# Sample softmax one pair ahead, and the last norm beside the last expert block

## The edit

It has three parts. In the sample attention, turning keys and computing scores become two functions; scores of the next pair are issued between the turned probabilities and the values of a pair, ScalarE takes the exponential ahead of copies, and the A values are multiplied in two groups by shape. The caches are loaded with four (near) and two (far) consecutive rows to a partition, and VectorE sorts the bias to match; the loads stand in another order. At the end, `x1` is loaded once all blocks but the last have been added; the last block's sums stay in SBUF, its rows of `x1` are gathered and added, and after all tiles are stored, its normed rows are stored over them by two indirect transfers, one for the prompt and one for the sample. The weighted sums of every block are taken at the head of the next block's step.

```diff
@@ attend, sync
-                for k in range(2):
-                    sp.dma_start(k_cache[:, b % 2, k, :], io["cache_b_k_far"][b][k]).then_inc(k_loaded[b % 2], 16)
+                sp.dma_start(k_cache[:, b % 2, 0:2, :], io["cache_b_k_far"][b]).then_inc(k_loaded[b % 2], 16)
...
+            load_k(0)
+            load_k(1)
+            load_v(0)
+            sp.wait_ge(valued, DUOS)
+            sp.dma_start(va_cache[:, :, :], io["cache_a_v"]).then_inc(va_loaded, 16)
             sp.wait_ge(heads_normed, 2 * QT_N)
...
+            load_w_out(2, 5)
+            load_k(2)
+            load_k(3)
+            load_v(1)
...
+            load_w_out(5, KD)
+            sp.wait_ge(w_out_loaded, 96)
@@ attend, scalar
             for r in range(PAIRS):
-                take_all(act, 0, "ks", 2 * r + 2)
...
                 exp(r, UNITS + r, SK, None)
+                if r:
+                    take_values(r - 1)
+                take_all(act, 0, "ks", 2 * r + 2)
                 take_all(act, 0, "ks", 2 * r + 3)
                 take_all(act, 0, "sout", r - 1)
                 take_all(act, 0, "sprobs", r)
@@ attend, vector
+            dve.wait_ge(turned, groups_of("ka")[-1] + 1)
+            step(nc.vector.tensor_copy(bias_tiles[:, 0:FARK].rearrange("p (k c) -> p k c", k=2),
+                                       bias_sb[:, 0:FARK].rearrange("p (c k) -> p k c", k=2)))
+            step(nc.vector.tensor_copy(bias_tiles[:, FARK:FARK + NEARK].rearrange("p (k c) -> p k c", k=4),
+                                       bias_sb[:, FARK:FARK + NEARK].rearrange("p (c k) -> p k c", k=4)))
+            step(nc.vector.tensor_copy(bias_tiles[:, FARK + NEARK:SK], bias_sb[:, FARK + NEARK:SK]))
             take_keys(1)
@@ attend, tensor
-            for b in range(NB):
-                out = value[1][:, 32 * b:32 * b + 32]
-                cols = slice(32 * (b % 4), 32 * (b % 4) + 32)
-                nc.tensor.matmul(out, va_cache[:, b, :], probsT[:, b // 4, 0, cols], start=True, stop=False)
-                ins = nc.tensor.matmul(out, va_new[:, b, :], probsT[0:NT, b // 4, 1, cols], start=False, stop=True)
+            for old in (True, False):
+                for b in range(NB):
+                    cols = slice(32 * (b % 4), 32 * (b % 4) + 32)
+                    ins = nc.tensor.matmul(value[1][:, 32 * b:32 * b + 32], va_cache[:, b, :] if old else va_new[:, b, :],
+                                           probsT[:, b // 4, 0, cols] if old else probsT[0:NT, b // 4, 1, cols],
+                                           start=old and b == 0, stop=not old and b == NB - 1, skip_group_check=True)
...
             for r in range(PAIRS):
-                keys(r + 1)
+                if r + 1 < PAIRS:
+                    turn_keys(r + 1)
                 if r:
                     turn_values(r - 1)
                 pe.wait_ge(scaled, 2 + r + 1)
...
+                if r + 1 < PAIRS:
+                    sample_scores(r + 1)
                 wait_taken(pe, groups_of("sprobs", r)[-1])
@@ experts, sync
-            total = sp.value_load(ends[0:1, NE:NE + 1], min_val=NE, max_val=MAXB)
-            sp.wait_ge(y_stored, 16 * total)
+            last = sp.value_load(ends[0:1, NE + 1:NE + 2], min_val=NE - 1, max_val=MAXB - 1)
+            sp.wait_ge(y_stored, 16 * last)
@@ experts, gpsimd
+            nc.gpsimd.indirect_dma_start(out=last_x, out_offset=None, in_=io["x1"],
+                                         in_offset=bass.IndirectOffsetOnAxis(ap=out_id[:, :], axis=0)).then_inc(last_gathered, 16)
+            pool.wait_ge(last_number, 1)
+            pool.wait_ge(last_scaled, 1)
+            pool.wait_ge(out_stored, 16 * TT)
+            nc.gpsimd.sem_inc(begun, 1)
+            for rows_of, numbers, n in (("y_prompt", out_id, SEQ), ("y_sample", sample_id, NB * NT)):
+                nc.gpsimd.indirect_dma_start(out=io[rows_of], out_offset=bass.IndirectOffsetOnAxis(ap=numbers[:, :], axis=0),
+                                             in_=y_out[:, :], in_offset=None, bounds_check=n - 1, oob_is_err=False).then_inc(last_stored, 16)
@@ experts, vector
             for t in range(TT):
+                if t == 3:
+                    store_sums(total)
+                    dve.wait_ge(y_act, total)
+                    dve.wait_ge(y_dve, total)
+                    dve.wait_ge(last_gathered, 16)
+                    nc.vector.tensor_tensor(y_out[:, :], y_out[:, :], last_x, ALU.add).then_inc(last_added, 1)
+                norm(t, tokens(t), x1[t][0:tokens(t), :]).then_inc(scaled, 1)
+            norm(TT, P, y_out[:, :]).then_inc(last_scaled, 1)
@@ program
-        io[f"cache_b_{n}_near"] = [rows[b, SEQ // 2:SEQ].rearrange("(k p) c -> p k c", p=P) for b in range(NB)]
+        io[f"cache_b_{n}_far"] = [rows[b, 0:SEQ // 2].rearrange("(a r k) c -> a r k c", r=8, k=2)[:, 0:NT // 2, :, :] for b in range(NB)]
+        io[f"cache_b_{n}_near"] = [rows[b, SEQ // 2:SEQ].rearrange("(p k) c -> p k c", p=P) for b in range(NB)]
```

More of the change, by code:

```diff
@@ L673, in attend @@
         ka_cache = p.sb("ka_cache", [P, NB, P])
+        bias_tiles = ka_cache[:, :, :].rearrange("p b c -> p (b c)")[:, 0:SK]
         kaT_s = p.sb("kaT_s", [P, NB, AK])
@@ L914, in load_v, with load_w_out @@
                 to, loaded = v_place(b)
-                for k in range(2):
-                    sp.dma_start(to[:, k, :], io["cache_b_v_far"][b][k]).then_inc(loaded, 16)
+                sp.dma_start(to[:, 0:2, :], io["cache_b_v_far"][b]).then_inc(loaded, 16)
                 sp.dma_start(to[:, 2:SKT, :], io["cache_b_v_near"][b]).then_inc(loaded, 16)
                 sp.dma_start(v_new[:, b % 4, :], io["b_v_new"][b]).then_inc(loaded, 16)
[L921 to L926, removed]
+            def load_w_out(k0, k1):
+                sp.dma_start(w_out[:, k0:k1, :], io["w_out"][P * k0:P * k1, :].rearrange("(k p) c -> p k c", p=P)).then_inc(w_out_loaded, 16)
+            load_k(0)
[3 more added lines that the diff above has]
+            sp.dma_start(va_cache[:, :, :], io["cache_a_v"]).then_inc(va_loaded, 16)
             sp.wait_ge(heads_normed, 2 * QT_N)
@@ L1013, in _, with take_values @@
             take_all(act, 0, "aprobs")
+            def take_values(r):
+                act.wait_ge(valued, DUOS + 1 + r + 1)
+                if r:
+                    act.wait_ge(turned, groups_of("sout", r - 1)[0] + 1)
+                nc.scalar.activation(values_s[:, :], value[0][:, 0:BW], ACT.Copy).then_inc(values_taken, 1)
             for r in range(PAIRS):
-                take_all(act, 0, "ks", 2 * r + 2)
                 act.wait_ge(biased, UNITS + 2 + r + 1)
@@ L1024, in _ @@
                 take_all(act, 0, "sprobs", r)
[L1025 to L1028, removed]
+            take_values(PAIRS - 1)
             take_all(act, 0, "sout", PAIRS - 1)
@@ L1139, in _ @@
                 dve.wait_ge(exped, UNITS + 2 + (r - 1 if r >= 2 else 0))
-                nc.vector.tensor_tensor_reduce(negs[:, r % 2, 0:SK], score[(r + 1) % 2][:, 0:SK], bias_sb[:, :], -1.0, 0.0 - MASK,
+                nc.vector.tensor_tensor_reduce(negs[:, r % 2, 0:SK], score[(r + 1) % 2][:, 0:SK], bias_tiles, -1.0, 0.0 - MASK,
                                                ALU.add, ALU.min, neg_max[:, col:col + 1]).then_inc(biased, 1)
-                take_keys(2 * r + 2)
                 dve.wait_ge(exped, UNITS + 2 + r + 1)
@@ L1145, in _ @@
                 nc.vector.tensor_scalar(probs[:, r % 2, 0:SK], probs[:, r % 2, 0:SK], recip[:, col:col + 1], None, ALU.mult).then_inc(scaled, 1)
+                take_keys(2 * r + 2)
                 take_keys(2 * r + 3)
@@ L1253, in _, with turn_keys @@
             ins.then_inc(scored, 1)
[L1255 to L1259, removed]
+            def turn_keys(r):
                 if r:
@@ L1262, in keys @@
                 for b in (2 * r, 2 * r + 1):
-                    pe.wait_ge(k_loaded[b % 2], 48 * (r + 1))
+                    pe.wait_ge(k_loaded[b % 2], 32 * (r + 1))
                     for n in groups_of("ks", b):
@@ L1268, in keys, with sample_scores @@
                         ins.then_inc(turned, 1)
+            def sample_scores(r):
+                buf = score[(r + 1) % 2]
                 wait_taken(pe, groups_of("ks", 2 * r + 1)[-1])
@@ L1279, in keys @@
                                 ins.then_inc(scored, 1)
-            keys(0)
+            turn_keys(0)
+            sample_scores(0)
             for x, n in enumerate(groups_of("aprobs")):
@@ L1383, in mix_out @@
         first_slot = p.sb("first_slot", [P, NE])
-        ends_f = p.sb("ends_f", [P, NE + 1])
+        ends_f = p.sb("ends_f", [P, NE + 2])
         slot_i = p.sb("slot_i", [P, TT, 2], I32)
@@ L1678, in _ @@
                                                 op0=ALU.mult, op1=ALU.add))
+            step(nc.vector.tensor_scalar(ends_f[:, NE + 1:NE + 2], ends_f[:, NE:NE + 1], -1.0, None, ALU.add))
             step(nc.vector.tensor_copy(ends[:, :], ends_f[:, :]))
@@ L1686, in _ @@
```

(81 more changed lines are left out.)

11 lines of the change are left out of this document (2 added, 9 removed).

## The computation

```python
def dilated_sample(q, k_all, v_all, L, table):      # B heads, sample
    T = q.shape[1]
    t = jnp.arange(T)[:, None]
    outs, lses = [], []
    for w, r in B_BRANCHES:                         # (128,1), (512,4), (2048,16)
        m = jnp.arange(w // r + 1)[None, :]
        idx = L + t - r * m
        dist = jnp.broadcast_to(r * m, idx.shape)
        o, lse = gather_attention(q[:, :, :, None], k_all, v_all, idx, dist, table)
        outs.append(o); lses.append(lse)
    return combine_branches(outs, lses)

yp = yp + hier_moe(rmsnorm(yp, norm_ffn[l]), ...)   # top-2 experts: y = x1 + sum of two experts
ys = ys + hier_moe(rmsnorm(ys, norm_ffn[l]), ...)
y_prompt = rmsnorm(yp, norm_final)
y_sample = rmsnorm(ys, norm_final)
```

## Where the time went without the edit

| | us |
|---|---|
| median of three runs | 1154.96 (1153.05 to 1156.83) |
| profiled execution, its own time | 1156.61 |
| profiled execution, span | 1154.8 |
| TensorE busy | 1045.9 (91%) |
| VectorE busy | 591.5 (51%) |
| ScalarE busy | 480.5 (42%) |
| GpSimd busy | 144.6 (13%) |

### Profiler output for the unedited kernel

One profiled execution on the slowest core, in us unless ns is written; L12 is line 12 of the kernel. 1 busy time (PEld: TensorE's weight loads), 2 busy tenths in 40 slices (PEclk: granted clock), 3 DMA queues, 4 the chain that ended last, 5 costly groups with the idle time before them and its releaser, 6 DMA issues. The chain is left out here.

```text
span 1154.8 us, 16329 instructions
## 1 busy us (share of the span) xinstructions
PE 1045.9 (91%) x5907; PEld 856.7 (74%) x5908; DVE 591.5 (51%) x971; ACT 480.5 (42%) x746; POOL 144.6 (13%) x135
## 2 busy tenths in 40 slices
PE   4999999999999988877999569999999999999970
PEld 4779999998766656446888458888887878888860
DVE  4421441110366653225355755665599966559744
ACT  5321100011466652224233343455468655547434
POOL 0000000000100000001000021221234422222430
PEclk9999999999999998988999769999999999999995
DMA  6325121102440009756322665668799966879629
GB/s 211 128 79 219 55 56 55 57 1 92 123 133 1 2 6 297 233 166 204 110 110 100 219 246 199 187 224 290 247 392 393 377 217 226 290 249 392 194 62 337
DMA packets 104161, 207.34 MB, mean 180 GB/s; under 512 B 12648, under 2 KB 47249, under 8 KB 104075
## 3 DMA queue, kind: packets, MB, share of 16 engines
q1 hardware_dynamic: 96764, 179.89, 44.3%
q0 software_dynamic: 7344, 26.74, 8.9%
HBM read 175.75 MB, written 36.55 MB: 184 GB/s over the span
## 5 line engine op out<-in xcount | busy, mean ns | idle before, releaser
L605 PE MATMUL bank<-xT_hi,w_hi 128*128 128x384 f32 (+1 forms) x432 | 94.7, 327 | 0.0
L605 PE MATMUL bank<-xT_rest,w_hi 128*128 128x384 f32 (+1 forms) x432 | 94.0, 326 | 0.0
L605 PE MATMUL bank<-xT_hi,w_rest 128*128 128x384 f32 (+1 forms) x432 | 94.0, 326 | 0.0
L1976 POOL DMA_INDIRECT x_rows<-y_out,out_id x24 | 60.2, 2510 | 182.4 <-DVE rows L2043 168.3
L1828 DVE TENSOR_TENSOR down_rest<-w_down,down_hi 128x2048 fp32r<-128x2048 f32 x32 | 71.9, 2287 | 18.8 <-ACT down_hi L1823 17.9
L2108 PE MATMUL gate<-gate_hi,rowsT_hi 128*128 128x512 f32 x192 | 76.8, 400 | 0.7 <-ACT rowsT_hi L1990 0.7
L2109 PE MATMUL gate<-gate_rest,rowsT_hi 128*128 128x512 f32 x192 | 77.4, 403 | 0.0
L2143 PE MATMUL y<-down_hi,hidT_hi 128*128 128x512 f32 x192 | 77.0, 401 | 0.0
L2109 PE MATMUL up<-up_rest,rowsT_hi 128*128 128x512 f32 x192 | 75.8, 395 | 0.0
L1828 DVE TENSOR_TENSOR gate_rest<-w_gate,gate_hi 128x2048 fp32r<-128x2048 f32 x32 | 73.1, 2283 | 4.7 <-ACT gate_hi L1823 4.7
L2108 PE MATMUL up<-up_hi,rowsT_hi 128*128 128x512 f32 x192 | 75.3, 392 | 0.0
(11 more groups left out here) (288 smaller groups left out, 2083.6 us busy)
## 6 DMA issues: line engine op xcount, KB each, us to landing
w_gate<-in_w_gate SPq DMA_DIRECT2D x16, 2048.0 KB, 12.8
w_up<-in_w_up SPq DMA_DIRECT2D x16, 2048.0 KB, 13.0
w_down<-in_w_down SPq DMA_DIRECT2D x16, 2048.0 KB, 14.1
stage<-in_w_in SPq DMA_DIRECT2D x6, 1536.0 KB, 6.9
k_cache<-in_cache_b_k SPq DMA_DIRECT2D x8, 768.0 KB, 6.6
bias_scratch<-bias_one_row SPq DMA_DIRECT2D x1, 5800.0 KB
mixT<-in_x_prompt SPq DMA_DIRECT2D x8, 512.0 KB, 3.8
x<-in_x_prompt SPq DMA_DIRECT2D x8, 512.0 KB, 4.3
```

Of the source, the lines that this page charges most:

```text
L605: ins = nc.tensor.matmul(bank[3 * (n % 2) + i][:, 0:m], w_tiles(wt, n // CH + 1)[:, k, cols], xt[:, k, c:c + m], start=(k == 0 and x == 0) ...
L1976: nc.gpsimd.indirect_dma_start(out=io["x1"], out_offset=bass.IndirectOffsetOnAxis(ap=out_id[:, :], axis=0), in_=y_out[:, :], in_offset=Non ...
```

## Expected

TensorE with short waits was taken to bound the sample attention, and transfers the end; 9 to 10 us less in the attention and 12 us less at the end gave 1134 us, between 1126 and 1144.

## On the chip

New time over old: 0.9898, so faster.

The kernel after took 1143.44 us (median of four runs, 1142.47 to 1145.71) beside 1155.47 us (1153.05 to 1156.83) for the kernel before: a ratio of 0.9898, 95% interval 0.9879 to 0.9917, or 12.0 us less. The prediction was 1134 us with a range of 1126 to 1144: it forecast 21.5 us less.

The account below looks back on a forecast made before the run.

Parts of the forecast that it names:

- The two mechanisms: Fewer short TensorE waits and shorter matmuls in the sample attention; an earlier end, where transfers set the pace.
- 9 to 10 us less in the attention: Sample attention, about 431 to 523 us: sum of grouping, clock and removed waits, less the bias sorting.
- 6 us of waits: Sample attention: scores one pair ahead and exponential ahead of copies remove TensorE waits, 6 us together.
- Grouping the A values by shape: Sample attention: 32 alternating passes in 7.47 us should fall to about half, saving 3.5 to 4 us.
- 1 us was counted beside it for the clock: A values and the next 7.63 us: the granted clock of 0.66 may recover in part, 1 us.
- Sorting the bias: Sample attention: sorting on VectorE ahead of the second batch element's keys costs 1.5 us.
- The rival, the low clock for the whole sample attention: Sample attention: TensorE's new order keeps the clock low, 67 us of matmuls grow about 27, 1161 us; slower 0.04.
- The larger runs shorten transfers that did not end a wait: Cache loads in the sample attention: larger runs shorten transfers on which no wait ended; no gain counted.
- The end falls near 1142.5: 12 us less: From the last expert block on: the end falls near 1142.5 instead of 1154.8, 12 us less.
- last tile normed, from the last matmul's end: End: after the sums (1120.4), the add and six norms of 1.4 us reach 1131.5.
- its store landed: End: after the norms to 1131.5, stores land near 1135.
- two scattered stores landed: End: two more scattered stores take about 7.5 us, by the 6.17 us of one and its issue.

Follow-up runs that it names:

- the attention alone: The change with the experts and final norm of the kernel before put back, against the kernel before: 1146.19 us, ratio 0.9884.
- the end alone: The change with the sample attention, cache layout and load order of the kernel before put back, against the kernel before: 1154.19 us, ratio 0.9967.

## Afterwards

### Why the prediction was right in direction and too high in size

The forecast was 1134 us, 21.5 us less; 12.0 us came, and 1143.44 us lies inside the upper end of the range of 1126 to 1144 by 0.6 us. The two mechanisms are there; the sum was too large at the end.

**The main cause of the 12.0 us.** The attention for the sample tokens got 10.7 us shorter in the trace (78.9 us in place of 89.6 us), because the scores of the next pair now run between the turned probabilities and their use, and the exponential no longer stands behind key copies. With that order alone put back, the same stretch took 89.3 us and the kernel 1154.90 us; the kernel with the new order that ran beside it took 11.9 us less by the ratios (0.9855 and 0.9958), of which 2.1 us are those of a signal told below and 9.8 us remain. The size of the gain varies from trace to trace, as the place of the low clock does: the stretch took 74.6 to 81.0 us in five traces with the new attention and 88.7 to 89.6 us in three with the old order. The last norm beside the last block gives the rest: from the last matmul of the experts to the end of the span it took 27.6 us in place of 34.6 us. That part alone, with the old attention, gave 3.8 us (ratio 0.9967), since it also delays the first gather.

**"9 to 10 us less in the attention": the sum held, in part by luck.** The waits of TensorE between the first turned keys of pair 1 and the last values of pair 2 fell from 8.4 to 1.6 us; the prediction had counted 6 us of waits, and 6.7 us went. That step was right. Grouping the A values by shape was to save 3.5 to 4 us of their 7.47 us, and 1 us was counted beside it for the clock. The stretch did fall to 3.8 us, but the grouping is worth only about 1.5 us of that: at the full clock the passes started 0.166 us apart when shapes alternated and 0.118 us apart when grouped. The other 2.1 us are the clock, which was low for 18 of the 32 passes before and for none after. The prediction had read a stretch at a granted clock of 0.66 as the price of the shapes. Those 2.1 us didn't stay: in this trace the low clock (0.57 granted) fell on the first scores instead, which took 7.10 us for 4.13. Further on TensorE's busy time fell by 4.1 us at the same 292 records with the granted clock at 0.96 instead of 0.92; with the old attention at 0.96 it was 46.0 us where the change has 43.9 us, so about half of the fall came with the order, a gain that the prediction hadn't counted. In five kernels with this attention the first scores took 4.13 us in three and 7.0 to 7.1 us in two, so the place of the low clock changes from execution to execution and no term should be built on it. Sorting the bias cost 1.2 us (a wait of 2.01 us in place of 0.83 us); 1.5 us was predicted.

**The rival, the low clock for the whole sample attention: it didn't come, and it was priced too low.** The granted clock in the main stretch of the pairs was 0.96. The prediction let 67 us of matmuls grow by 27 us. In the kernel before, groups of six passes that turn keys started 1.28 us apart where the granted clock was near 0.50 and 0.65 us apart at the full clock, so the growth would have been near 65 us, an estimate from these two figures.

**"The larger runs shorten transfers that did not end a wait": true of the kernel before, wrong for the faster pairs.** With the old layout in the new order TensorE waited 0.57 and 1.55 us for values to land, 2.1 us in all, and for nothing such in the change. The 1.2 us of sorting were saved in return, and the first scores took 4.13 us in place of 7.10, as they also do in three of the five kernels with the new layout; the kernel's time stayed the same (ratio 0.9893 beside 0.9898).

**"The end falls near 1142.5: 12 us less": the step that failed.** 7.0 us came. The terms, each counted from the one above it, and the first from the last matmul's end (1120.2 before, 1113.15 after):

| term | predicted, us | measured, us | difference |
|---|---|---|---|
| last tile normed, from the last matmul's end | 11.3 | 14.4 | +3.1 |
| its store landed | 3.5 | 3.3 | -0.2 |
| two scattered stores landed | 7.5 | 5.1 | -2.4 |
| to the end of the span | 0 | 4.8 | +4.8 |

The first term assumed that three tiles would be normed when the last sums are ready. They weren't: the loads of `x1` were issued at 1102.9, behind the store of the last block but one, and the first tile reached ScalarE 8.4 us later, at 1111.3. VectorE began its norm at 1112.9, at the last matmul's end, so the sums were taken at 1117.1 and all ten norms and the add stand in one row on VectorE, 16 us long. The last term was left out altogether. The change makes GpSimd the last engine, and it drains for 4.32 us before the program ends. In the kernel before it drained for 4.23 us at 1129.8, hidden beside the norms. With the scattered stores left out but GpSimd's waits kept, the stretch from the last matmul to the end took 22.7 us; with the waits out too it took 18.2 us and GpSimd drained 24 us before the end. The run times of that last kernel are too spread (ratio 0.9795 to 0.9866) to show the 4.5 us by themselves; the traces show it.

**What the prediction didn't have at all: 2.1 us at the first gather.** The change lets GpSimd give a signal ahead of its first gather. That puts its small copy 0.05 us behind VectorE's subtraction instead of 0.02 us ahead, and the copy takes 2.28 us in place of 0.18 us. With the signal moved behind the gather the copy took 0.18 us and the kernel 1141.94 us, a ratio of 0.9855. In the five other kernels that kept this signal ahead it took 2.28 or 2.29 us; with the old end, which has no such signal, 0.18 us. The Trainium skill, SBUF — State Buffer, section "SBUF: two separate sides", says that VectorE and GpSimd share a pair of ports as an exclusive lock, which a VectorE instruction with two SBUF inputs and a GpSimd instruction that reads SBUF contend for, and the second blocks until the first is done. The trace agrees: the subtraction reads two SBUF tiles and lasts 2.25 us, and the copy that started behind it lasted 2.28 us. The other way round nothing can be seen: behind the copy of 0.18 us the two subtractions took 4.50 us in place of 4.49 us.

**What stays open.** A further 1.3 us went between the experts' first rows and their last matmul (a lead of 8.4 us fell to 7.0 us). This stretch took 446.1 to 447.2 us in seven traces with the experts of the change and 445.8 us in both with those of before, so 0.3 to 1.4 us belong to that part of the change; which of its edits costs them no run shows. Ratios of different rounds differ by more than the traces: the kernel with the moved signal is 5.0 us faster than the change by the ratios where its trace shows 2.1 us. 2.4 us of that come from the kernel before, which took 1157.83 us beside the one and 1155.47 us beside the other. In that same round the attention alone gave 13.4 us (10.6 to 16.2) and the end alone 3.8 us, 17.2 us together, beside 16.8 us for the whole change with the moved signal.

### What to carry to other kernels

When a second engine's result is needed by TensorE soon, put work that is ready between the request and its use; here that removed 6.7 us of waits, the longest of them 1.7 us. Before you put the time of a stretch down to the form of its instructions, look at the clock that was granted in it: of 3.6 us that the grouped passes seemed to save, 2.1 us were the clock's. Before you give the last transfer of a program to GpSimd, look for its drain in the sequencer's rows and add it to the sum. When a change moves small GpSimd instructions, compare their durations in both traces: one shift of 0.07 us cost 2.1 us.

### What the runs showed of the hardware that was not expected

- GpSimd's drain took 4.15 to 4.32 us after it had issued indirect transfers, in the eight traces where it started after the last of them had landed, and 6.63 us in the one where it started behind the issue of the last gather; SyncE's took 0.007 us.
- A GpSimd copy of one column took 0.18 us or 2.28 us, decided by whether it started 0.02 us ahead of a VectorE subtraction with two SBUF inputs or 0.05 us behind.
- At the full clock matmuls with 32 columns started 0.118 us apart when all 16 in a row had weights of one shape, and 0.166 us apart when 128-row and 8-row weights alternated. At a granted clock of 0.50 the alternating ones started 0.28 us apart.
- Cache rows in larger pieces moved faster at the same load of the DMA engines. Two stretches in the pairs had 341 and 360 GB/s at a DMA share of 0.99 in the change, and 303 and 287 GB/s at 1.04 and 0.99 with the old layout.
